# First three gate/up units taken in turn over each input tile, with the first norm's sums behind the third unit

### Which function is being tuned?

```python
def rmsnorm(x, g):
    y = x * lax.rsqrt(jnp.mean(x * x, axis=-1, keepdims=True) + RMS_EPS)
    return y * g

x = x + 0.5 * rmsnorm(swiglu(rmsnorm(x, g_ffn1_pre), w1_gate, w1_up, w1_down), g_ffn1_post)
# swiglu(h, w_gate, w_up, w_down) = (silu(h @ w_gate) * (h @ w_up)) @ w_down
# x: 1024 x 1024, w1_gate and w1_up: 1024 x 2752, w1_down: 2752 x 1024
```

### What does the change do?

Before, TensorE took step 0 and 1 of unit 0, step 0 and 1 of unit 1, then steps 2 to 7 with units 0 and 1 in turn, and then unit 2 by itself, with the sums of the norm ahead of its step 5 and the spreading ahead of step 2 of unit 3. Now steps 0 to 7 are each taken for units 0, 1 and 2 in turn; the sums stand ahead of step 0 of unit 3, the spreading ahead of its step 4. Unit 2 is loaded and split in two halves, as units 0 and 1 were, and the loads, the copies and the subtractions are put in that order. No arithmetic is added or taken away.

```diff
-                load_x(1)
                 load_half(1, 0)
+                load_x(1)
+                load_half(2, 0)
                 load_x(2)
                 load_x(3)
                 load_half(0, 1)
                 load_x(4)
                 load_half(1, 1)
+                load_half(2, 1)
                 for k in range(5, DT):
                     load_x(k)
-                load(2)
...
                     half_hi_of(0, 0)
                     act.wait_ge(gain_in, 16)
                     x_hi(0)
+                    half_hi_of(1, 0)
                     x_hi(1)
-                    half_hi_of(1, 0)
+                    half_hi_of(2, 0)
                     x_hi(2)
                     x_hi(3)
                     x_square(0)
                     half_hi_of(0, 1)
+                    x_square(1)
                     x_hi(4)
-                    x_square(1)
                     half_hi_of(1, 1)
+                    half_hi_of(2, 1)
+                    x_square(2)
                     x_hi(5)
-                    x_square(2)
+                    x_square(3)
                     x_hi(6)
+                    x_square(4)
                     x_hi(7)
-                    x_square(3)
-                    hi(2)
-                    for k in range(4, DT):
+                    for k in range(5, DT):
                         x_square(k)
...
                     half_lo_of(0, 0)
                     x_lo(0)
+                    half_lo_of(1, 0)
                     x_lo(1)
-                    half_lo_of(1, 0)
+                    half_lo_of(2, 0)
                     x_lo(2)
                     x_lo(3)
                     half_lo_of(0, 1)
                     x_lo(4)
                     half_lo_of(1, 1)
+                    half_lo_of(2, 1)
                     for k in range(5, DT):
                         x_lo(k)
...
-                    lo(2)
...
                 def first_units():
-                    for u, k in [(0, 0), (0, 1), (1, 0), (1, 1)] + [(u, k) for k in range(2, DT) for u in (0, 1)]:
+                    for u, k in [(u, k) for k in range(DT) for u in range(PLAIN)]:
...
-                        if u == 2 and k == 5:
+                        if u == 3 and k == 0:
                             first_norm_sums()
-                        if u == 3 and k == 2:
+                        if u == 3 and k == 4:
                             first_norm_spread()
                         unit_step(u, k)
...
-                    for u in (2, 3, 4):
+                    for u in (3, 4):
                         gate_up_unit(u)
```

More of the change, by code:

```diff
@@ L333, in layer_program @@
         piece_in = [{w: sem(f"piece_in{n}_{w}") for w in PIECES} for n in (0, 1)]
-        half_in = [sem(f"half_in{n}") for n in (0, 1)]
+        half_in = [sem(f"half_in{n}") for n in range(PLAIN)]
         x_in = [sem(f"x_in{n}") for n in range(DT)]
@@ L535, in _ @@
                 load_x(0)
+                load_half(1, 0)
                 load_x(1)
-                load_half(1, 0)
+                load_half(2, 0)
                 load_x(2)
@@ L1676, in gate_up_unit @@
                 def gate_up_unit(u):
-                    if u < PLAIN:
-                        lo_ready(pe, u)
                     if u == 4:
```

### What does the profiler show before the change?

One profiled execution on the slowest core, in us unless ns is written; L12 is line 12 of the kernel. 1 busy time (PEld: TensorE's weight loads), 2 busy tenths in 40 slices (PEclk: granted clock), 3 DMA queues, 4 the chain that ended last, 5 costly groups with the idle time before them and its releaser, 6 DMA issues.

```text
span 686.8 us, 12508 instructions; the slowest of 8 cores (684.9 to 686.8 us)
## 1 busy us (share of the span) xinstructions
PE 675.6 (98%) x4092; PEld 640.7 (93%) x4092; DVE 501.8 (73%) x710; ACT 344.7 (50%) x526; POOL 101.6 (15%) x94
## 2 busy tenths in 40 slices
PE   9999999999999999999999999999999999999996
PEld 9999999999999999999999999999888878888884
DVE  4699998788878878887633335864977645899994
ACT  6864342442343253264633333643754635887872
POOL 1013211311321231100110111422002000000000
PEclk9999999999999999999999999999999999999999
DMA  8414223222222222144565434345974079999990
GB/s 235 150 36 108 78 77 94 77 78 79 81 78 80 86 76 78 32 124 147 199 207 168 152 123 154 130 146 166 311 226 132 1 238 282 330 344 312 335 344 38
DMA packets 35950, 105.28 MB, mean 153 GB/s; under 512 B 4320, under 2 KB 4384, under 8 KB 35760
## 3 DMA queue, kind: packets, MB, share of 16 engines
q1 hardware_dynamic: 34704, 101.07, 45.9%
q10 hardware_dynamic: 592, 2.19, 1.0%
q0 software_dynamic: 592, 1.23, 0.8%
HBM read 103.60 MB, written 0.52 MB: 152 GB/s over the span
## 4 chain that ended last, share of the span: by engine, by line
PE 88%; DVE 4%; issue 2%; ACT 2%; DMA 2%; SPq 1%; POOL 0%; DVEq 0%; POOLq 0%; ACTq 0%
PE ps L1649 27%; PE ps L1651 26%; PE ps L1650 26%; PE ps L1837 3%; DMA plain_raw<-weights_dram 2%; PE ps L1843 1%; DVE slot L985 1%; DVE h L1106 1%; SPq L532 1%; PE ps L1937 1%; PE ps L1949 1%; PE ps L1715 1%; ACT x_raw L622 1%; PE ps L1925 1%; ACT x_sq L583 0%
## 5 line engine op out<-in xcount | busy, mean ns | idle before, releaser
L985 DVE TENSOR_TENSOR slot<-raw,slot 128x1024 fp32r<-128x1024 f32 x138 | 163.7, 1225 | 82.6 <-ACT slot L579 82.4
L1649 PE MATMUL ps<-x_ops,op 128*128 128x344 f32 x564 | 180.7, 320 | 0.5 <-DVE op L1027 0.5
L1650 PE MATMUL ps<-x_ops,op 128*128 128x344 f32 x564 | 180.5, 320 | 0.0
L1651 PE MATMUL ps<-x_ops,op 128*128 128x344 f32 x564 | 180.4, 320 | 0.0
L579 ACT ACTIVATE slot<-raw 128x1024 fp32r<-128x1024 f32 x138 | 142.1, 1058 | 36.7 <-DMA raw<-weights_dram 27.1
L1649 PE MATMUL ps<-h,slot 128*128 128x344 f32 x336 | 107.7, 321 | 0.2
L1651 PE MATMUL ps<-h,slot 128*128 128x344 f32 x336 | 107.5, 320 | 0.0
L1650 PE MATMUL ps<-h,slot 128*128 128x344 f32 x336 | 107.3, 319 | 0.0
L1649 PEld LDWEIGHTS ps<-x_ops,op 128*128 128x128 f32 x564 | 106.0, 188 | 0.8 <-issue 0.8
L1651 PEld LDWEIGHTS ps<-x_ops,op 128*128 128x128 f32 x564 | 105.9, 188 | 0.0
L1650 PEld LDWEIGHTS ps<-x_ops,op 128*128 128x128 f32 x564 | 105.8, 188 | 0.0
(11 more groups left out here) (219 smaller groups left out, 970.0 us busy)
## 6 DMA issues: line engine op xcount, KB each, us to landing
raw<-weights_dram SPq DMA_DIRECT2D x138, 512.0 KB, 8.4
op_raw<-weights_dram SPq DMA_DIRECT2D x80, 256.0 KB, 2.8
x_raw<-xT_dram SPq DMA_DIRECT2D x8, 344.0 KB, 8.5
x1T<-xT_dram SPq DMA_DIRECT2D x8, 344.0 KB, 4.6
band<-band_dram ACTq DMA_DIRECT2D x1, 1280.0 KB, 7.6
plain_raw<-weights_dram SPq DMA_DIRECT2D x4, 256.0 KB, 7.5
plain_raw<-weights_dram SPq DMA_DIRECT2D x1, 512.0 KB, 12.8
g_mix_post<-g_mix_post_dram ACTq DMA_DIRECT2D x1, 512.0 KB, 6.1
```

Source lines behind the costliest of these rows:

```text
L985: dve.tensor_tensor(unit(u, 1), raw(u), unit(u, 0).bitcast(F32), ALU.subtract).then_inc(lo_dve, 1)
L1649: pe.matmul(acc, s[0], m[0], start=first, stop=False)
L1650: pe.matmul(acc, s[0], m[1], start=False, stop=False)
L1651: return pe.matmul(acc, s[1], m[0], start=False, stop=last)
```

### What were the times without the change?

| | before |
|---|---|
| median of 3 runs | 689.3 us (688.83 to 704.22) |
| profiled execution, time / span of its slowest core | 688.59 us / 686.8 us |
| PE busy | 675.6 us (98%) |
| DVE busy | 501.8 us (73%) |
| ACT busy | 344.7 us (50%) |
| DMA, mean over the span | 153 GB/s |
| granted TensorE clock, mean of the slowest core | 0.999 |
| all waits of PE that the trace names | 5.1 us, 1.4 of them ahead of the first warm-up matmul |

### Faster or slower?

The kernel now needs 1.0% more time.

The changed kernel took 696.9 us (median of 4 runs, 694.8 to 697.4) against 690.0 us of the kernel before beside it (median of 4 runs, 688.8 to 704.2): 1.0103 of it, with a 95% interval of 1.0089 to 1.0117. That is about 7 us slower, outside the predicted range. Runs in a slower state of the chip, such as the one of 704.2 us, are left out of every mean and ratio here, though not out of that median.

What follows compares the result with a forecast made beforehand. The prediction took TensorE, busy 98% of the span, as the bound. The mean 0.6 us later plus a 0.7 us gap made 1.3 us, taken as 0.9 us after shorter waits: 690.2 us, range 687.9 to 691.8 us.

Steps and rivals of the forecast that it cites:

- the predicted range: Time of the whole kernel: 687.9 to 691.8 us around 690.2 us, with chance 0.98 for within 2%.
- What sets the end of the stretch: Ahead of pair 2: VectorE's subtraction at 51.63 us releases it, after nearly unbroken work from the norm's mean at 33.15 us.
- The time of the mean: Sums in TensorE's list: 18 more matmuls add 2.9 us, a 0.42 us gap goes; mean 0.6 us later.
- the predicted 1.3 us: VectorE's list from the mean on: late by 0.6 us from the sums' new place plus 0.7 us from the new gap.
- The way from the mean to the spreading: Mean to spreading chain: keeps its 4.1 us, so the gap ahead of the spreading shrinks to about 0.6 us.
- The new gap at the start: TensorE wants unit 2 at 11.1 us, its half is subtracted by 11.8 us: a wait of 0.7 us, delaying the sums too.
- What is won back: VectorE's list: some tenths may be won back by shorter waits, so 0.9 us is taken.

Runs made afterwards that it cites:

- the later runs: The changed kernel run again as it stands, on another chip with the kernel before beside it: 1.0064 of the kernel before (1.0038 to 1.009).

### Why was the prediction wrong?

The main cause of the loss is that the first norm's mean comes 3.1 us later (the mean of squares, which VectorE takes from TensorE's sums; all such times are means of the eight cores), and that VectorE's list hands this on whole, so that pair 2, the first of the units multiplied as 2x2 blocks, starts 3.3 us later (51.9 to 55.3 us); that is 3.3 of the 5.3 us that the average core lost. The mean is late because its sums stand in TensorE's list behind 18 more matmuls (2.9 us) and behind a wait for unit 3's weights (1.1 us). The gap that TensorE gets there then lets its clock fall from 2.4 to 1.2 GHz, for 1.5 us more. With only the norm's sums and spreading moved and the units in the old order, pair 2 was already 2.4 us late and the kernel took 1.0051 of the time before. With matmuls that nobody reads put into the two new gaps of TensorE and everything else as changed, the granted clock stayed at 1.00, and the mean of the cores' spans was 3.1 us over the kernel before, against 4.6 us of the changed kernel on another chip (the kernel before took 687.3 us on both).

- **What sets the end of the stretch.** The prediction said that VectorE's list from the norm's mean on releases pair 2, and that a smaller wait ahead of the spreading gives nothing back. That was right. From the spreading to pair 2 it is 15.2 to 15.3 us in both kernels. Moving the spreading two steps forward moved a gap of about 2 us from one place to the other, and the spreading itself started at 39.9 us where it had been 40.0 us.
- **The time of the mean.** The prediction had TensorE do the sums as soon as it comes to them, at 32.2 us, or 32.9 us with a new gap near the start, and so the mean 0.6 us and in all 1.3 us later than before. This is the step that failed. On the same core (core 2), which had started 0.65 us sooner, TensorE came to them at 32.3 us, but there the sums waited 1.09 us (1.1 to 1.2 us on every core) for the first piece of unit 3's weights, which stands ahead of them in the list. That piece was late because ScalarE's copy of unit 0's result stands ahead of it, and unit 0 now ends with the other two: the copy starts at 31.4 us, where it was 29.8. With the sums moved ahead of this wait, pair 2 started at 54.1 in place of 55.3 us. With the old order of units and the new places of the norm, the wait was not there on most cores.
- **One core's rows.** The prediction read all its times before from core 2, whose mean came at 33.15 us; the mean of the eight cores was 32.5 us, and the earliest had 31.7. After, all eight lay between 35.0 and 35.9 us. Core 2 shows 1.8 us, where the cores lost 3.1 us on the average. The wait of 1.1 us and these 0.7 us make up most of the way from the predicted 1.3 us to 3.3.
- **The way from the mean to the spreading.** The prediction had this way keep the 4.1 us that it took before. It took 4.2 us on six cores, but 5.1 us on cores 2 and 5, where the clock fell behind the sums and TensorE came later to the spreading. So pair 2 was 2.8 us late on core 2, though its mean was only 1.8 us late.
- **The new gap at the start.** It was put at 0.7 us on core 2, for unit 2's first half, and measured 0.56 us, and TensorE waited there for what was forecast, VectorE's subtraction of that half. That the size fits is in part luck: the half was subtracted at 11.0 us and not at 11.8, and TensorE wanted it at 10.7 us and not at 11.1, as it had started 0.65 us sooner. Two other cores waited 1.0 and 1.4 us, and five not at all. Loads, copies and subtractions in the new order, with TensorE's list as before, took 1.001 of the time before (0.9996 to 1.0023): 0.8 us at pair 2 and 0.4 us in the mean of the spans, too little to show in the time of the slowest core.
- **What is won back.** The prediction took the time to be 0.9 us longer and not the whole 1.3 us, for shorter waits in VectorE's list. There was nothing: the lateness of the spreading, 3.3 us, is that of pair 2.
- **The clock.** It was left out, which put its cost at nothing. About twelve matmuls behind the gap stood 0.29 us apart in place of 0.16, which is 12 x 0.13 = 1.6 us, and from pair 2 to the down projection it took 253.7 in place of 252.3 us; with the gaps filled it took 252.3 us again. With only the norm's places changed, the four cores whose clock fell took 253.8 us for that stretch, and the four others of the same execution 252.2 or 252.3 us. The Trainium skill, in the page TensorE: Matmul & The Clock Gate, section Part 1: The HAM clock gate, says that a gate sets the engine's clock by how busy it has been of late, with 1.2 and 2.4 GHz as its two levels. The traces agree in kind: idle time was what came ahead of each fall, and filling it kept the clock up.

The average core of the profiled execution lost 5.3 us: 3.3 until pair 2, 1.5 until the down projection, and 0.5 behind it. The slowest core, core 2, lost 8.3 us: 2.8, 1.5 and 4.0, and of the last part the cause stays open. There it waited 1.2 us at 314 us, and 2.6 us at 667 us for a slot that was split late, behind a load that took 18 us; neither wait was there on this core in the kernel before, though core 4 had one like the first, of 1.3 us. In the later runs the slowest core of the kernel before was also 2.1 us above the mean of its cores, against 2.4 us of the changed kernel. There the changed kernel took 1.0064 of the time before (1.0038 to 1.009), less than the 1.0103 of the first chip. Why the spread among the cores was small in the kernel before's first profile, and whether the change widens it, these runs don't say.

### What carries over to other kernels?

When a small chain (sums, scale, spread) crosses three engines and each has its list in program order, follow every wait that stands ahead of it in each list, on all cores: here a wait for weights, in the same function, held the norm's sums for 1.1 us. Moving such work later in TensorE's list costs what it makes late downstream, even where its own waits shrink; the place of the second half only says where TensorE idles. Read the times before on all cores too: the one that the prediction took had its mean 0.7 us later than the average. In a kernel at 98% TensorE, ask of each gap that grows past what the trace has already shown whether the clock survives it, and price a fall from the rows.

### What did the hardware show that was not expected?

The same gap does not always bring the clock down. With the sums moved ahead of the wait for weights, all cores had a gap of 2.4 us ahead of pair 2; on five the clock fell and on three it stayed. Windows of core 0, where it stayed, and of core 2, where it fell (the granted clock is the third number from the right):

```profile
54.00:58.00 4.00, 4.00 (x27) 4.00 (x27) 4.00 (x7) 2.44 (x4) 0.35 (x1) 1.00 0.61 142
...
54.00:58.00 4.00, 3.80 (x14) 3.83 (x15) 4.00 (x6) 1.49 (x3) 0.00 (x0) 0.57 0.66 153
```

Core 0 did 27 matmuls in that stretch and core 2 did 14. Behind a gap of 1.1 to 1.2 us and the twelve short matmuls of the sums, the clock of the changed kernel fell on two cores in one execution and on seven in another. At the lower level the matmuls were 0.288 us apart against 0.158, 1.8 times and not twice as far.
